# Where the crowded-expert check stands, how many extra blocks there are, and which side attention projects first

## What was changed

- Layer 0's experts: 3 extra blocks instead of 5 (the two in the opening and one group gone with it: opening of 4, three groups of 7, 10 last blocks; 35 in all). The fixed experts are 0 and 2, so expert 1 may be moved in front of an extra block like the others.
- The check stands 10 blocks from the end in layer 0 and 8 experts from the end in layer 1, instead of 4 and 4. The work that lay beside the third of the last four blocks lies beside the last but one.
- Layer 1's last `w2` is loaded in two halves of 1 MB, and its lowering waits for them one by one.
- The second attention projects keys before queries, and its sums, square roots and norms go keys first.

```diff
+        sides = (0, 1) if ns == 2 else (1, 0)
...
-                for j in range(2):
-                    pe.wait_ge(squared, u * 2 + (j + 1))
-                    if j == 0:
+                for n, j in enumerate(sides):
+                    pe.wait_ge(squared, u * 2 + (n + 1))
+                    if n == 0:
...
-                pieces = [lambda: q(0, 1, 2, 3), lambda: q(4, 5, 6, 7), lambda: k(0, 1, 2, 3), lambda: k(4, 5, 6, 7)]
+                first_side, second_side = (q, k) if ns == 2 else (k, q)
+                pieces = [lambda: first_side(0, 1, 2, 3), lambda: first_side(4, 5, 6, 7),
+                          lambda: second_side(0, 1, 2, 3), lambda: second_side(4, 5, 6, 7)]
...
-                    square(u + 1, 0)
+                    square(u + 1, sides[0])
                 copy(u, nq - 1)
                 if more:
-                    square(u + 1, 1)
+                    square(u + 1, sides[1])
...
-        EXTRAS, GROUPS, LAST_BLOCKS = 4 if ns == 2 else 0, 4, 4
-        opening = [(0, 0, False), (1, 1, False), (1, 1, True), (2, 0, False), (3, 1, False)]
-        group = opening + [(4, 0, False), (5, 1, False)]
-        if not EXTRAS:
-            opening, group = ([b for b in some if not b[2]] for some in (opening, group))
+        EXTRAS, GROUPS, LAST_BLOCKS = 3 if ns == 2 else 0, 3, 10
+        FIXED = (0, 2) if EXTRAS else (0, 1)
+        opening = [(0, 0, False), (1, 1, False), (2, 0, False), (3, 1, False)]
+        group = [(0, 0, False), (1, 1, False), (1, 1, True), (2, 0, False), (3, 1, False), (4, 0, False), (5, 1, False)]
...
-                    do(v.tensor_scalar(movable, K.iota, 1.5, None, ALU.is_gt))
+                    do(v.memset(movable, 1.0))
+                    for e in FIXED:
+                        do(v.memset(movable[:, e:e + 1], 0.0))
...
+                    do(v.memset(at_block[:, 1:2], 2.0))
+                    do(v.memset(at_block[:, 2:3], 1.0))
...
-            FIRST, OPEN = N_EXP - 4, 2
+            LAST, OPEN = 8, 2
+            FIRST = N_EXP - LAST
...
+                            elif isinstance(k, int) and k + 2 == N_EXP - 1:
+                                dst, src = expert_tiles(K, l, k + 2, s)[2]
+                                for f, landed in ((0, w2_in[s]), (2, w2_rest)):
+                                    sp.dma_start(dst[:, f:f + 2, :], src[:, f:f + 2, :]).then_inc(landed, 16)
...
-                    for m in range(4):
+                    for m in range(LAST):
                         k, s = FIRST + m, m % 2
...
+                        if k == N_EXP - 1:
+                            pe.wait_ge(w2_in[s], (k - s) * 8 + 16)
+                            lower_one(s, (0, 1))
+                            pe.wait_ge(w2_rest, 16)
+                            lower_one(s, (2, 3)).then_inc(down_done, 1)
...
-                refill(N_EXP - 6, 0, FIRST_BLOCKS - 2, FIRST_BLOCKS, n + 1)
-                refill(N_EXP - 5, 1, FIRST_BLOCKS - 1, FIRST_BLOCKS + 1)
-                for m in range(2):
-                    refill(N_EXP - 4 + m, m, FIRST_BLOCKS + m, FIRST_BLOCKS + m + 2)
+                left = N_EXP - LAST_BLOCKS
+                refill(left - 2, 0, FIRST_BLOCKS - 2, FIRST_BLOCKS, n + 1)
+                refill(left - 1, 1, FIRST_BLOCKS - 1, FIRST_BLOCKS + 1)
+                for m in range(LAST_BLOCKS - 2):
+                    refill(left + m, m % 2, FIRST_BLOCKS + m, FIRST_BLOCKS + m + 2)
```

More of the change, by code:

```diff
@@ L1590, in step @@
             def step(u, s, first=False, more=True, then=True):
-                for j in range(2):
-                    act.wait_ge(summed, u * 2 + j + 1)
+                for n, j in enumerate(sides):
+                    act.wait_ge(summed, u * 2 + n + 1)
                     t = slice(starts[j], NTOK)
                     act.activation(rs[j][:, t], K.ps[:, 4 + j, t], ACT.Ln, scale=1.0 / A_DH, bias=K.eps).then_inc(root_logs, 1)
-                    act.wait_ge(root_logs, u * 2 + (j + 1))
+                    act.wait_ge(root_logs, u * 2 + (n + 1))
                     act.activation(rs[j][:, t], rs[j][:, t], ACT.Exp, scale=-0.5).then_inc(rooted, 1)
@@ L1628, in _ @@
             weights(1, 1, 0, v_projected)
-            square(0, 0)
-            square(0, 1)
+            square(0, sides[0])
+            square(0, sides[1])
             weights(1, 1, 1, q_projected)
@@ L1672, in unit @@
                 ch = Chain(v, chain, u * CHAIN)
-                for j, g in enumerate((C_QG, C_KG)):
-                    v.wait_ge(rooted, u * 2 + j + 1)
+                for n, j in enumerate(sides):
+                    g = (C_QG, C_KG)[j]
+                    v.wait_ge(rooted, u * 2 + n + 1)
                     t = slice(starts[j], NTOK)
@@ L2378, in stage_moe @@
             apart = lambda i, n: K.f((101 if l == 0 else 62) + 0.125 * i, n)
-            movable, over, over_upto, chosen, at_block, step, twice = (apart(i, 32) for i in range(7))
+            movable, over, over_upto, chosen, at_block, step = (apart(i, 32) for i in range(6))
             in_order, upto, from_ = (apart(7 + 2 * i, 64) for i in range(3))
-            behind = [apart(13 + 0.25 * i, EXTRAS + i) for i in range(2)]
+            behind = [apart(13 + 0.25 * i, EXTRAS) for i in range(2)]
             steps = apart(13.5, over_steps)
@@ L2392, in _ @@
                 for i in range(2):
-                    load_up(sp, 1, 1, i)
+                    load_up(sp, FIXED[1], 1, i)
                 if ns == 1:
@@ L2620, in _ @@
                 if EXTRAS:
-                    do(v.scalar_tensor_tensor(out=ovr, in0=twice, scalar=-float(S), in1=ovr, op0=ALU.mult, op1=ALU.add))
+                    do(v.scalar_tensor_tensor(out=ovr, in0=chosen, scalar=-float(S), in1=ovr, op0=ALU.mult, op1=ALU.add))
                 do(v.tensor_scalar(le, cumb, K.pidx, None, ALU.is_le))
@@ L2665, in _ @@
                     do(v.tensor_scalar(over, at_block, 1.0, None, ALU.add))
-                    do(v.scalar_tensor_tensor(out=le, in0=over, scalar=K.pidx, in1=twice, op0=ALU.is_equal, op1=ALU.mult))
+                    do(v.scalar_tensor_tensor(out=le, in0=over, scalar=K.pidx, in1=chosen, op0=ALU.is_equal, op1=ALU.mult))
                     do(v.tensor_scalar(ovr, cum, -float(S + A), None, ALU.add))
@@ L2752, in _ @@
                     refill(FIRST - 1, 1)
-                    for m in range(2):
-                        refill(FIRST + m, m)
+                    for m in range(LAST - 2):
+                        refill(FIRST + m, m % 2)
                     for j in range(KC // 2):
@@ L2773, in turn, with lower_one @@
                         return last
-                    def lower_one(s):
-                        for f in range(4):
+                    def lower_one(s, fs=range(4)):
+                        for f in fs:
                             for h in range(2):
@@ L3006, in _ @@
                     v.wait_ge(o_combined, n + 1)
-                    for m in range(4):
-                        expert(FIRST + m, m % 2, then=m < 2, alone=m == 0)
+                    for m in range(LAST):
+                        expert(FIRST + m, m % 2, then=m < LAST - 2, alone=m == 0)
                     split(N_EXP - 1, 1)
@@ L3125, in last_blocks @@
                     for m in range(LAST_BLOCKS):
-                        expert(FIRST_BLOCKS + m, m % 2, N_EXP - LAST_BLOCKS + m, first=m == 0, rows=m == 2)
+                        expert(FIRST_BLOCKS + m, m % 2, N_EXP - LAST_BLOCKS + m, first=m == 0, rows=m == LAST_BLOCKS - 2)
                     back(BLOCKS - 1, 1)
@@ L3186, in _ @@
                 for m in range(LAST_BLOCKS):
-                    expert(FIRST_BLOCKS + m, m % 2, with_rows=m == 2)
+                    expert(FIRST_BLOCKS + m, m % 2, with_rows=m == LAST_BLOCKS - 2)
             @block.vector
@@ L3264, in last_blocks @@
                     v.wait_ge(o_stored, extra + 1)
-                    expert(at, 0, at + 2)
-                    expert(at + 1, 1, at + 3, 0)
+                    for m in range(LAST_BLOCKS - 2):
+                        expert(at + m, m % 2, at + m + 2, (m - 1) % 2 if m else None)
                     diagonals()
-                    expert(at + 2, 0, None, 1)
+                    end = at + LAST_BLOCKS - 1
+                    expert(end - 1, 0, None, 1)
                     weigh(range(SC * 5 // 8))
-                    expert(at + 3, 1, None, 0, beside=range(SC * 5 // 8, SC * 7 // 8))
+                    expert(end, 1, None, 0, beside=range(SC * 5 // 8, SC * 7 // 8))
                     weigh(range(SC * 7 // 8, SC))
                     v.wait_ge(w_ready, SC)
-                    store(at + 3, 1)
+                    store(end, 1)
                 first_blocks()
```

20 lines of the change are left out of this document (9 added, 11 removed).

## The computation

```python
def _diff_attend(q, k, v, lam):
    s = jnp.einsum('bhcqd,bhckd->bhcqk', q, k).astype(jnp.float32) * (A_DH ** -0.5)
    p = jax.nn.softmax(s, axis=-1)
    w = p[:, :, 0] - lam * p[:, :, 1]
    return jnp.einsum('bhqk,bhkd->bhqd', w.astype(v.dtype), v)

def _moe(h, router_w, router_b, w1, w3, w2):
    ...
    s = jax.nn.sigmoid((h @ router_w).astype(jnp.float32))
    sb = s + router_b.astype(jnp.float32)
    gscore = jnp.sum(lax.top_k(sb.reshape(N, G, E // G), 2)[0], axis=-1)
    _, gidx = lax.top_k(gscore, TOPK_GROUPS)
    ...
    _, eidx = lax.top_k(jnp.where(emask, sb, -jnp.inf), K)
    ...
    def expert_block(args):
        xe, e = args
        return (jax.nn.silu(xe @ w1[e]) * (xe @ w3[e])) @ w2[e]
```

## Baseline

| | |
|---|---|
| median of 3 runs | 3026.26 us (3017.52 to 3030.87) |
| the profiled execution | 3023.76 us, span 3022.0 us |
| PE busy | 2688.3 us (89%) |
| DVE busy | 1447.6 us (48%) |
| ACT busy | 922.6 us (31%) |
| moved by DMA | 615.88 MB, mean 204 GB/s |
| expert loads (`in_e_w`) | 192 of 2048 KB |

### Profiler output for the unedited kernel

How to read it: one execution, slowest core, us unless ns; L and a number is a source line. 1 busy time by engine, 2 the same in 40 slices (tenths; PEclk the granted TensorE clock), 3 DMA queues, 4 the chain that set the end, 5 groups by cost and what they waited for, 6 DMA issues and landing times. The chain is left out here.

```text
span 3022.0 us, 41191 instructions
## 1 busy us (share of the span) xinstructions
PE 2688.3 (89%) x16025; PEld 1956.7 (65%) x16025; DVE 1447.6 (48%) x2697; ACT 922.6 (31%) x1589; POOL 0.2 (0%) x4
## 2 busy tenths in 40 slices
PE   7998999979999898999998989888799987988887
PEld 4777866657787775555454658866679886544444
DVE  6677745558455666111111676554455555222222
ACT  5222244442434322111110243444444452111000
POOL 0000000000000000000000000000000000000000
PEclk9999999989999998999999989999899998999998
DMA  6333511034211451799999412411142245999998
GB/s 280 126 139 139 184 63 63 28 118 153 84 56 56 167 193 67 299 421 429 428 428 423 166 76 97 141 72 56 39 150 85 70 154 241 408 429 428 428 428 339
DMA packets 58082, 615.88 MB, mean 204 GB/s; under 512 B 7710, under 2 KB 9696, under 8 KB 11104
## 3 DMA queue, kind: packets, MB, share of 16 engines
q1 hardware_dynamic: 57440, 613.91, 51.0%
q10 hardware_dynamic: 512, 0.25, 0.0%
HBM read 613.08 MB, written 1.05 MB: 203 GB/s over the span
## 5 line engine op out<-in xcount | busy, mean ns | idle before, releaser
L191 PE MATMUL ps<-rounded,rounded 128*128 128x256 f32 (+1 forms) x1856 | 633.4, 341 | 50.4 <-DVE rounded L182 27.1
L193 PE MATMUL ps<-rounded,rounded 128*128 128x256 f32 (+1 forms) x1856 | 623.2, 336 | 0.0
L192 PE MATMUL ps<-rounded,rounded 128*128 128x256 f32 (+1 forms) x1856 | 623.1, 336 | 0.0
L182 DVE TENSOR_TENSOR rounded<-low_arena,rounded 128x1024 fp32r<-128x1024 f32 (+2 forms) x348 | 371.6, 1091 | 256.5 <-ACT rounded L178 251.8
L191 PEld LDWEIGHTS ps<-rounded,rounded 128*128 128x128 f32 x1856 | 356.1, 192 | 94.7 <-issue 24.0
L192 PEld LDWEIGHTS ps<-rounded,rounded 128*128 128x128 f32 x1856 | 356.2, 192 | 34.9 <-issue 0.5
L193 PEld LDWEIGHTS ps<-rounded,rounded 128*128 128x128 f32 x1856 | 355.8, 192 | 35.4
L178 ACT ACTIVATE rounded<-low_arena 128x1024 fp32r<-128x1024 f32 (+3 forms) x344 | 313.6, 950 | 185.8 <-PE ps L193 110.3
L167 PE MATMUL ps<-high_arena 128*128 128x256 f32 (+3 forms) x1072 | 267.1, 403 | 52.5 <-DVE high_arena L949 18.0
L2316 PE MATMUL ps<-high_arena,low_arena 128*64 128x256 f32 x2368 | 266.6, 383 | 19.3 <-issue 9.1
L2766 PE MATMUL ps<-high_arena,low_arena 128*64 128x256 f32 x2048 | 235.7, 385 | 45.7 <-DMA high_arena<-in_e_w 33.6
(11 more groups left out here) (468 smaller groups left out, 2908.7 us busy)
## 6 DMA issues: line engine op xcount, KB each, us to landing
high_arena<-in_e_w SPq DMA_DIRECT2D x192, 2048.0 KB, 19.0
low_arena<-in_d_wm SPq DMA_DIRECT2D x48, 1024.0 KB, 4.9
low_arena<-in_d_wml SPq DMA_DIRECT2D x32, 1024.0 KB, 4.9
low_arena<-in_d_wh SPq DMA_DIRECT2D x16, 1536.0 KB, 6.5
high_arena<-in_d_modlater SPq DMA_DIRECT2D x24, 1024.0 KB, 4.9
low_arena<-in_d_wa SPq DMA_DIRECT2D x16, 1536.0 KB, 6.5
low_arena<-in_d_modlater SPq DMA_DIRECT2D x16, 1024.0 KB, 5.3
low_arena<-in_d_wo SPq DMA_DIRECT2D x8, 1024.0 KB, 5.0
```

Source lines behind the costliest of these rows:

```text
L182: return v.tensor_tensor(lo, raw, hi.bitcast(F32), ALU.subtract)
L191: pe.matmul(out, l_hi, r_hi, start=(k == 0), stop=False)
L192: pe.matmul(out, l_lo, r_hi, start=False, stop=False)
L193: last = pe.matmul(out, l_hi, r_lo, start=False, stop=(k == n - 1))
```

## Forecast, written ahead of the run

Transfers were taken to bound the two expert loops, TensorE the rest. Gains 12.9 + 4.4 + 8.8 + 5.1 = 31.2 us gave 2992.6 from the profiled execution, 2995.1 from the median; forecast 2994, range 2983 to 3008.

## Measured

Run time went down by 0.81%.

The changed kernel takes 3002.56 us (median of five runs, 2999.68 to 3006.2) against 3026.26 before: 23.7 us less, a ratio of 0.9919 with a 95% interval of 0.9903 to 0.9935, which is 20 to 29 us. The profiled execution took 3006.2 us, span 3004.4. Forecast were 2994 and a range of 2983 to 3008: direction and range held, 31.2 us of gain were forecast and about three quarters of it came.

What follows compares the result with a forecast made beforehand.

Steps and rivals of the forecast that it cites:

- Layer 0, 12.9 us forecast: Layer 0's expert loop: opening without the extra block plus earlier check, last lowering at 1673.3 instead of 1686.13, gain 12.9 us.
- the hole: Layer 0's opening: transfers at share 0.14 from 1242 to 1251, 7.7 us lost to a late refill, won back.
- the lag: Layer 0's end: last lowering 5.9 us after the last load's end; an earlier check lets loads pace the end.
- 4.5 were left at the end: Layer 1's end: of 9.8 us lateness three experts won back 5.3; seven would leave nothing, gain 4.4 us.
- Keys first: Second attention: a key piece fills 1.25 of the 1.39 us wait in seven units, gain 8.8 us.
- The clock: Second attention: three drops to 1.2 GHz right behind the wait go with it, gain 5.1 us.
- Halves and routing at 0: Layer 1's last matrix in halves frees nothing, and routing's small VectorE operations lie beside TensorE's gathering: 0 each.
- TensorE as the bound of layer 0: Rival for layer 0's loop: TensorE bounds it, 24 + 6 instead of 12.9 gained, 2978 us; chance 0.05.
- the crowded loop: Rival at layer 0's check: a crowded expert enters it, four blocks and a drain added, about 3060 us; chance 0.02.
- the uncovered refill: Rival at both checks: the late refill is not covered, twice 12.3 us lost, gain 6.6, 3020 us; chance 0.03.
- the half gains: Rival: the attention and layer 0's tail both pay half, their gains shrink to 13.4, 3008 us; chance 0.08.
- Rival 1: Second attention: clock drops stay or move, only the clock term fails, gain 26.1, about 3000 us; chance 0.14.

Runs made afterwards that it cites:

- a_open: The kernel before without the opening's extra block, with four groups and the check still four blocks from the end: 3013.39 us, −0.44%.
- a_check: The kernel before with layer 0's check ten blocks from the end and three groups, the opening's extra block kept: 3023.11 us, −0.10%.
- c_best: The changed kernel with four of layer 1's last eight experts looped, and the attention's turning matmuls waiting for the logarithm, not the root: 2992.35 us.

## Review

### Why the prediction was right, and where it was off

Over all profiles the stages give 14.9 us (layer 0's loop, 467.4 in four profiles without the edits against 452.5 in eight with them) + 11.1 (attention, 203.8 against 192.7) + 1.6 = 27.6 us, inside the interval of 20 to 29; the medians of the parts alone add up to 13.9 + 10.6 − 0.4 = 24.1, against 23.7 for the whole. So the stages fall 3.6 us short of the 31.2 forecast: layer 0 gave 2.0 more, layer 1 and the second attention 2.8 less each. The further 3.9 us down to the measured 23.7 are not accounted for, and the five times of the kernel before lie 13 us apart.

- **Layer 0, 12.9 us forecast:** 13.3 in the two profiles, 14.9 in the mean. The step held: transfers set the end, the hole was the opening's block, the lag at the check was repaid. Inside it two sizes were off and cancelled, which is luck: 1.6 us more from the hole, 1.1 less from the lag. The share of 0.23 at 1680 was read as the end of the loads, but the last transfer landed at 1681.82, so the lag was 4.3 us and not 5.9; and the hole was worth 9.3 us of landing and not 7.7; the rate in the row of the hole, 31 GB/s against 426, gives 8.3, closer than its share. The repayment took eight blocks behind the last extra, as forecast: four ahead of the check and four behind it.
- **Layer 1, 4.4 us forecast:** 2.4 in the two profiles, 1.6 in the mean. The step "4.5 were left at the end" failed. It put the last landing at 3004.3, where the share had fallen to 0.30; by the record of landings it was 3005.95. That takes 1.65 off. Another 1.2, in the mean, went to the instruction packets of the code written out behind the check, a cost that the forecast did not have. 4.4 − 1.65 − 1.2 = 1.55.
- **Keys first, 8.8 us forecast:** 8.3, with no wait of its size in its place. A unit without a drop takes 25.94 us in a_open and 24.70 after, 1.24 less, where 1.25 was forecast. The mechanism was right.
- **The clock, 5.1 us forecast:** this term was mis-sized. It was 4.4 in the profile before, but 3.0 in the mean of seven, since one execution has three drops there and another none. The Trainium skill, TensorE: Matmul & The Clock Gate, section What's actually happening, has the point of change vary from run to run. The trace agrees as far as the number of drops goes (0 to 3 with the same code of this attention), but not on their place: inside the units they stood only behind the wait, and without it there were none. So the forecast's choice to take the drops off with the wait held, and its size was one execution's. That rule would have taken the whole 5.1 off, and forecast 3000; measured were 3002.56.
- **Halves and routing at 0, late refill at 0:** held, with shares of 0.98 and 0.99 at the check and a routing stretch of about the same length (63.3 and 61.7 us).
- **The halves by the page on transfers:** the estimate from DMA: Bandwidth & Descriptors, section Measured, of the Trainium skill was 7.4 us lost. The halves landed 2.47 and 2.44 us apart, 4.91 together, where one 2 MB load takes 4.89; the trace decides against it here. The estimate was shaky by itself: that row's two figures, 6.15 us and 341 GB/s, do not go together for 1 MB, and it is for loads issued from GpSimd. Nor did show as much as was read there: 4.9 us from issue to landing is twice what 1 MB takes at 426 GB/s.
- **Rivals:** TensorE as the bound of layer 0 is refuted by a_check, the crowded loop was not entered (the page of after counts 2240 of the raise's matmuls in layer 0, 64 for each of 35 blocks), the uncovered refill and the half gains did not come. Rival 1, that the clock term fails, was nearest by its 3000 alone: the drops inside the units did go. They were worth 3.0 us and not 5.1, and layer 1 gave less.

The two profiled executions also lie at opposite ends: before's first raise at 1219.97 is the second earliest of thirteen (1219.36 to 1229.22; c_best, with another first attention, is left out), after's at 1229.12 the second latest. Stage by stage they agree with the other profiles; their whole spans differ by 17.6 us, less than the 23.7 that the change brings.

### What to carry to other kernels

Where transfers set a loop's end, find the hole in them and the landing of the last load, from the landings and not from the share's tail, and count a saved block on the compute engine only if no load waits behind it. Fill a wait by moving enough independent work ahead of it; which of two kinds it was did not matter here. Code written out beside a saturated stream came through the same transfer engines, so a short loop can beat an unrolled tail: here by 1.6 us of layer 1's loop, too little to show in the whole time.

### What was not expected of the hardware

Each instruction packet of 16 KB held a transfer engine for about 1.07 us, and behind the checks single loads landed 5.3 to 6.4 us behind the one before instead of 4.89, some right behind a check and some further into unrolled code. The Trainium skill, Runtime: NRT & Kernel Launch, section Instruction fetch mechanics, calls the cost of such a block mostly hidden; beside a share of 1.00, eight experts written out instead of four cost 1.2 us of landing in layer 1. And the same code ahead of layer 0's loop, but for the routing, took 1219.4 to 1229.2 us: some 10 us, as much as most single edits here. The time lost to drops to 1.2 GHz there rises with it on the whole, from 32.4 to 41.1 us over the thirteen profiles.
